# Attention's products in whole float32 instead of three split passes, with a longer ring of weights

**Profile.** The page is one execution under the profiler, slowest core; times in us unless marked ns, Lnnn a source line. Parts: engine busy times, 40 slices in busy tenths (PEclk is TensorE's granted clock), DMA queues, the critical chain, the costliest instruction groups (busy, mean ns, idle before and its releaser), DMA issues.

```text
span 365.4 us, 4254 instructions; the slowest of 8 cores (343.1 to 365.4 us)
## 1 busy us (share of the span) xinstructions
PE 340.2 (93%) x1549; PEld 226.9 (62%) x1549; DVE 183.2 (50%) x273; ACT 178.4 (49%) x283; POOL 4.0 (1%) x18
## 2 busy tenths in 40 slices
PE   5999999999999999999989999999998999996553
PEld 4785777778888888887656666666666433341110
DVE  2966730356532334386869999999954101000000
ACT  4966631376354342595499787788831221110000
POOL 4000000000000000000000000000000000000000
PEclk9886888888888888888899999999999999999998
DMA  7999990000009970089999999999999999999991
GB/s 160 340 322 335 326 290 10 0 0 2 0 12 305 309 273 2 0 255 338 333 341 344 313 321 338 346 342 298 332 345 341 347 292 332 343 349 342 291 346 52
DMA packets 26756, 91.03 MB, mean 249 GB/s; under 512 B 3304, under 2 KB 3664, under 8 KB 26736
## 3 DMA queue, kind: packets, MB, share of 16 engines
q1 hardware_dynamic: 26736, 90.76, 76.1%
HBM read 90.48 MB, written 0.26 MB: 248 GB/s over the span
## 4 chain that ended last, share of the span: by engine, by line
PE 83%; DMA 7%; DVE 5%; ACT 2%; issue 2%; SPq 0%; DVEq 0%; ACTq 0%
PE PS L984 20%; PE PS L985 19%; PE PS L986 19%; PE PS L1262 10%; DMA TOKEN<-in_weights 5%; PE PS L1297 3%; PE PS L1035 3%; PE PS L1091 2%; DVE RAW_LOW L739 2%; PE PS L1120 2%; DMA RAW<-in_weights 1%; PE PS L1282 1%; PE PS L1104 1%; PE PS L1106 1%; ACT HIGH_LOW L499 1%
## 5 line engine op out<-in xcount | busy, mean ns | idle before, releaser
L739 DVE TENSOR_TENSOR RAW_LOW<-RAW,HIGH_LOW 128x1024 fp32r<-128x1024 f32 x65 | 77.4, 1222 | 33.0 <-ACT HIGH_LOW L499 32.8
L499 ACT ACTIVATE HIGH_LOW<-RAW 128x1024 fp32r<-128x1024 f32 x65 | 65.9, 1050 | 15.8 <-PE PS L986 15.7
L984 PE MATMUL PS<-HIGH_LOW,HT 128*80 128x512 f32 x104 | 43.8, 422 | 1.2 <-DVE RAW_LOW L739 1.1
L986 PE MATMUL PS<-HIGH_LOW,HT 128*80 128x512 f32 x104 | 42.1, 404 | 0.0
L984 PE MATMUL PS<-HH,HIGH_LOW 128*128 128x512 f32 x64 | 29.0, 452 | 2.7 <-DVE RAW_LOW L748 2.7
L985 PE MATMUL PS<-RAW_LOW,HT 128*80 128x512 f32 x74 | 30.3, 409 | 0.0
L984 PE MATMUL PS<-HIGH_LOW,HH 128*128 128x512 f32 x64 | 29.0, 453 | 0.0
L986 PE MATMUL PS<-HH,RAW_LOW 128*128 128x512 f32 x64 | 27.8, 434 | 0.0
L985 PE MATMUL PS<-HL,HIGH_LOW 128*128 128x512 f32 x64 | 27.8, 434 | 0.0
L986 PE MATMUL PS<-HIGH_LOW,HL 128*128 128x512 f32 x64 | 27.7, 433 | 0.0
L985 PE MATMUL PS<-RAW_LOW,HH 128*128 128x512 f32 x64 | 27.7, 433 | 0.0
(11 more groups left out here) (186 smaller groups left out, 564.9 us busy)
## 6 DMA issues: line engine op xcount, KB each, us to landing
RAW<-in_weights SPq DMA_DIRECT2D x101, 512.0 KB, 18.3
TOKEN<-in_weights SPq DMA_DIRECT2D x32, 512.0 KB, 19.0
KEY<-in_weights SPq DMA_DIRECT2D x12, 512.0 KB, 18.6
VALUE<-in_weights SPq DMA_DIRECT2D x12, 512.0 KB, 18.6
HIGH<-in_weights SPq DMA_DIRECT2D x6, 512.0 KB, 19.4
XT<-in_x_t SPq DMA_DIRECT2D x8, 256.0 KB, 7.3
RAW<-in_weights SPq DMA_DIRECT2D x6, 256.0 KB, 7.1
XOT<-in_x_q_t SPq DMA_DIRECT2D x1, 320.0 KB, 9.1
```

The source lines that it names most:

```text
L499: nc.scalar.activation(high(name), raw(name), ACT.Copy).then_inc(w_hi, 1)
L739: nc.vector.tensor_tensor(low(name), raw(name), high(name).bitcast(F32), ALU.subtract).then_inc(w_lo, 1)
L984: nc.tensor.matmul(out_, lh, rh, start=start, stop=False)
L986: return nc.tensor.matmul(out_, ll, rh, start=False, stop=stop)
```

**Old kernel.**

- time, median of 3 runs: 368.14 us (367.52 to 368.65)
- profiled execution: time: 367.12 us
- its span, slowest core (core 3): 365.4 us
- spans of the 8 cores: 345.9, 343.9, 362.0, 365.4, 349.3, 343.1, 347.3, 343.8 us
- mean granted TensorE clock of the 8 cores: 0.987, 0.995, 0.908, 0.902, 0.983, 0.999, 0.987, 0.977
- PE busy: 340.2 us (93%)
- DVE busy: 183.2 us (50%)
- ACT busy: 178.4 us (49%)
- DMA: 91.03 MB, mean 249 GB/s
- chain that ended last, core 3: PE 83%, DMA 7%, DVE 5%, ACT 2%, issue 2%

**Reference program.**

```python
def rmsnorm(x, g):
    y = xf * lax.rsqrt(jnp.mean(xf * xf, axis=-1, keepdims=True) + EPS)
    return (y * g).astype(x.dtype)

def stick_breaking_attention(h, w_qkv, q_gain, k_gain, w_o):
    qkv = jnp.einsum('bsd,de->bse', h, w_qkv).reshape(B, S, 3, N_HEADS, HEAD_DIM)
    q, k = rmsnorm(qkv[:, :, 0], q_gain), rmsnorm(qkv[:, :, 1], k_gain)
    ...
        z = jnp.einsum('bhqd,bhkd->bhqk', q_blk, k) * scale
        log_1m = jnp.where(mask, jax.nn.log_sigmoid(-z), 0.0)
        tail = lax.cumsum(log_1m, axis=3, reverse=True) - log_1m
        a = jnp.where(mask, jnp.exp(jax.nn.log_sigmoid(z) + tail), 0.0)
        return jnp.einsum('bhqk,bhkd->bhqd', a, v)
    ...
    return jnp.einsum('bse,ed->bsd', o, w_o)

def reference(...):
    for i in range(2):
        h = rmsnorm(x, mix_norm[i])
        x = x + (stick_breaking_attention(...) if i == 0 else multiscale_pool_mixer(...))
        h = rmsnorm(x, ffn_norm[i])
        x = x + swiglu_ffn(h, ffn_w_gu[i], ffn_w_down[i])
```

**Patch.** Keys, queries, values and the output projection multiply whole float32 tiles. `H` (scaled tokens) replaces `HH` and `HL`, `HTQ` replaces the split of the own tokens, `OT` replaces `OTH` and `OTL`; the splits of attention's weights are gone, and the plans are ordered anew. The ring has 30 slots (two tensors of 15). The six high parts of FFN 0 lie in a room over attention's buffers: four over the tokens, free once all keys and values are done, two over the keys, free once all scores are done. Four items of FFN 0 are split within the plans. The later rooms are KEY 1, VALUE0 2, VALUE1 2 and HIGH 6.

```diff
 PE_PLAN = [
-    ("first",), ("stats",), ("sums", 0), ("q", 0, 0), ("q", 0, 1), ("q", 0, 2), ("q", 0, 3), ("v", 0, 0), ("q", 1, 0),
...
+    ("first",), ("stats",), ("v", 0, 0), ("q", 0, 0), ("q", 0, 1), ("sums", 0), ("v", 0, 1), ("sums", 1), ("k", 3),
+    ("k", 4), ("sums", 2), ("q", 0, 2), ("q", 0, 3), ("v", 0, 2), ("q", 1, 0), ("turn", 0), ("q", 1, 1), ("q", 1, 2),
...
-SPLIT = PLACE["pool", 0]
+SPLIT_FROM, SPLIT = PLACE["gu", 0, 0, 0], PLACE["pool", 0]
...
-RAW_SLOTS, HI_SLOTS = 20, 6
+RING = 15
+RAW_SLOTS, HI_SLOTS = 2 * RING, 6
 
 ROOMS = {
-    "TOKEN": (8, max(USED["k", PAIRS - 1], USED["v", 3, 1])),
-    "KEY": (3, DONE_BEFORE["scores", PAIRS - 1]),
-    "VALUE": (4, DONE_BEFORE["mix", PAIRS - 1]),
+    "KEY": (1, DONE_BEFORE["scores", PAIRS - 1]),
+    "VALUE0": (2, DONE_BEFORE["mix", PAIRS // 2 - 1]),
+    "VALUE1": (2, DONE_BEFORE["mix", PAIRS - 1]),
     "HIGH": (HI_SLOTS, USED[ITEMS[SPLIT - 1]]),
 }
+
+TOKENS_DONE = max(USED["k", PAIRS - 1], USED["v", 3, 1])
+HI_ROOMS = {"TOKEN": (4, TOKENS_DONE), "KEY": (HI_SLOTS - 4, max(TOKENS_DONE, DONE_BEFORE["scores", PAIRS - 1]))}
...
-            HH = sb("HH", [P, KT, SEQ], F32R, attn)
-            HL = sb("HL", [P, KT, SEQ], F32R, attn)
+            H = sb("H", [P, KT, SEQ], where=attn)
...
-            OTH = sb("OTH", [P, PAIRS, OWN], F32R, attn)
-            OTL = sb("OTL", [P, PAIRS, OWN], F32R, attn)
+            OT = sb("OT", [P, PAIRS, OWN], where=attn)
...
+            def tokens(k):
+                dve.wait_ge(xt_loaded[k], 16)
+                nc.vector.tensor_scalar(H[:, k, :], XT[:, k, :], VEC[:, k:k + 1], None, ALU.mult).then_inc(h_done, 1)
...
             def keys(a):
-                wh, wl = item("k", a)
+                weights = whole_item("k", a)
 
                 pe.wait_ge(kn_done, {3: 1, 4: 2}.get(a, a - 1))
                 for k in range(KT):
-                    w = slice(k * P, (k + 1) * P)
-                    mm = passes(keys_bank(a), wh[:, w], wl[:, w], HH[:, k, :], HL[:, k, :], k == 0, k == KT - 1)
+                    mm = nc.tensor.matmul(keys_bank(a), weights[:, k * P:(k + 1) * P], H[:, k, :], start=k == 0, stop=k == KT - 1)
                 mm.then_inc(w_used, 1)
...
             def queries(c, i):
-                wh, wl = item("q", c, i)
+                weights = whole_item("q", c, i)
...
-                    mm = passes(queries_bank(c), h, l, wh[:, w], wl[:, w], k == 0, k == KT - 1)
+                    k = 2 * i + j
+                    mm = nc.tensor.matmul(queries_bank(c), HTQ[:, k, :], weights[:, half(j)], start=k == 0, stop=k == KT - 1)
...
                     for k in range(4 * i, 4 * i + 4):
-                        w = slice((k % 4) * 256, (k % 4 + 1) * 256)
-                        mm = passes(dst, HH[:, k, t], HL[:, k, t], wh[:, :, w], wl[:, :, w], k == 0, k == KT - 1)
+                        mm = nc.tensor.matmul(dst, H[:, k, t], weights[:, :, (k % 4) * 256:(k % 4 + 1) * 256],
+                                              start=k == 0, stop=k == KT - 1)
...
             def output(c, i):
-                wh, wl = item("wo", c, i)
+                weights = whole_item("wo", c, i)
                 if i == 0:
                     pe.wait_ge(kn_done, PAIRS - 1 + c)
-                pe.wait_ge(ol_done, 4 * (i + 1))
+                pe.wait_ge(ot_done, 4 * (i + 1))
                 for j in range(2):
-                    a, w = 2 * i + j, half(j)
-                    mm = passes(output_bank(c), OTH[:, a, :], OTL[:, a, :], wh[:, w], wl[:, w], a == 0, a == PAIRS - 1)
+                    a = 2 * i + j
+                    mm = nc.tensor.matmul(output_bank(c), OT[:, a, :], weights[:, half(j)], start=a == 0, stop=a == PAIRS - 1)
                 mm.then_inc(w_used, 1)
```

More of the change, by code:

```diff
@@ L50 @@
 PE_PLAN = [
-    ("first",), ("stats",), ("sums", 0), ("q", 0, 0), ("q", 0, 1), ("q", 0, 2), ("q", 0, 3), ("v", 0, 0), ("q", 1, 0),
[L52 to L57, removed]
+    ("first",), ("stats",), ("v", 0, 0), ("q", 0, 0), ("q", 0, 1), ("sums", 0), ("v", 0, 1), ("sums", 1), ("k", 3),
+    ("k", 4), ("sums", 2), ("q", 0, 2), ("q", 0, 3), ("v", 0, 2), ("q", 1, 0), ("turn", 0), ("q", 1, 1), ("q", 1, 2),
+    ("scores", 0), ("v", 0, 3), ("q", 1, 3), ("sums", 3), ("v", 1, 0), ("scores", 1), ("tails", 0), ("turn", 1),
+    ("sums", 4), ("k", 5), ("scores", 2), ("mix", 0), ("tails", 1), ("k", 6), ("scores", 3), ("v", 1, 1), ("tails", 2),
+    ("mix", 1), ("sums", 5), ("mix", 2), ("tails", 3), ("sums", 6), ("scores", 4), ("k", 7), ("tails", 4), ("scores", 5),
+    ("v", 1, 2), ("tails", 5), ("scores", 6), ("mix", 3), ("sums", 7), ("v", 1, 3), ("scores", 7), ("tails", 6), ("mix", 4),
+    ("wo", 0, 0), ("mix", 5), ("tails", 7), ("mix", 6), ("wo", 0, 1), ("mix", 7), ("wo", 0, 2), ("wo", 0, 3), ("wo", 1, 0),
     ("wo", 1, 1), ("wo", 1, 2), ("wo", 1, 3),
@@ L62 @@
 ACT_PLAN = [
[9 rows of a table removed]
[L72 to L76, removed]
+    ("const",), ("sq", 0), ("sq", 1), ("sq", 2), ("sq", 3), ("sq", 4), ("sq", 5), ("sq", 6), ("sq", 7), ("qsq",),
+    ("ksq", 0), ("rv",), ("vout", 0, 0), ("ksq", 1), ("rk", 0), ("vout", 0, 1), ("ksq", 2), ("rk", 1), ("ksq", 3),
+    ("rk", 2), ("qsqr", 0), ("rq", 0), ("vout", 0, 2), ("qs", 0), ("log", 0), ("vout", 0, 3), ("qsqr", 1), ("ksq", 4),
+    ("rq", 1), ("rk", 3), ("vout", 1, 0), ("log", 1), ("prob", 0), ("qs", 1), ("rk", 4), ("ksq", 5), ("log", 2),
+    ("mixed", 0), ("prob", 1), ("log", 3), ("vout", 1, 1), ("prob", 2), ("mixed", 1), ("ksq", 6), ("mixed", 2), ("rk", 5),
+    ("prob", 3), ("log", 4), ("rk", 6), ("ksq", 7), ("prob", 4), ("log", 5), ("vout", 1, 2), ("prob", 5), ("log", 6),
+    ("mixed", 3), ("rk", 7), ("vout", 1, 3), ("hi", "gu", 0, 0, 0), ("log", 7), ("prob", 6), ("mixed", 4),
+    ("hi", "gu", 0, 0, 1), ("mixed", 5), ("hi", "gu", 0, 1, 0), ("prob", 7), ("mixed", 6), ("hi", "gu", 0, 1, 1), ("mixed", 7),
 ]
 DVE_PLAN = [
-    ("tl", 0), ("flo", 0, 0), ("tl", 1), ("add", 1), ("flo", 1, 0), ("tl", 2), ("add", 2), ("flo", 2, 0), ("tl", 3),
-    ("add", 3), ("flo", 0, 1), ("tl", 4), ("add", 4), ("flo", 1, 1), ("tl", 5), ("add", 5), ("flo", 2, 1), ("tl", 6),
[7 rows of a table removed]
-    ("mixl", 1), ("soft", 4), ("ms", 7), ("mixl", 2), ("soft", 5), ("kn", 7), ("lo", "wo", 0, 2), ("mixl", 3), ("soft", 6),
-    ("mixl", 4), ("lo", "wo", 0, 3), ("soft", 7), ("mixl", 5), ("lo", "wo", 1, 0), ("lo", "wo", 1, 1), ("mixl", 6),
-    ("lo", "wo", 1, 2), ("lo", "wo", 1, 3), ("mixl", 7),
+    ("tokens", 0), ("tokens", 1), ("add", 1), ("tokens", 2), ("add", 2), ("tokens", 3), ("add", 3), ("tokens", 4), ("add", 4), ("tokens", 5),
+    ("add", 5), ("tokens", 6), ("add", 6), ("tokens", 7), ("add", 7), ("xos",), ("e2own",), ("e2",), ("small",), ("ms", 0),
[4 rows of a table added]
 ]
@@ L164, in slots_of @@
         if name[0] == "v":
-            pairs = [(max(a[0], b[0]), a, b) for a in free for b in free if b[1] == a[1] + 1 and b[1] < min(RAW_SLOTS, count)]
+            pairs = [(max(a[0], b[0]), a, b) for a in free for b in free if b[1] == a[1] + 1 and b[1] < RAW_SLOTS and b[1] % RING]
             _, a, b = min(pairs, key=lambda p: (p[0], p[1][0] + p[2][0], p[1][1]))
@@ L174 @@
 RAW_SLOT, RAW_BEFORE = slots_of(ITEMS, RAW_SLOTS, ROOMS)
-HI_SLOT, HI_BEFORE = slots_of(ITEMS[:SPLIT], HI_SLOTS, {})
+HI_SLOT, HI_BEFORE = slots_of(ITEMS[SPLIT_FROM:SPLIT], 0, HI_ROOMS)
 RAW_TURN = {name: sum(RAW_SLOT[n] == RAW_SLOT[name] for n in ITEMS[:i]) for i, name in enumerate(ITEMS)}
 def can_split(name, before, lag):
-    return HI_BEFORE[name] is None or USED[HI_BEFORE[name]] < USED[before] - lag
+    return HI_BEFORE[name] in HI_ROOMS or USED[HI_BEFORE[name]] < USED[before] - lag
 def build(nc, xt_in, xq_t_in, xq_in, xown_in, vec_in, rows_in, mask_in, table_in, w_in, out):
@@ L218, in build @@
             XSQUARES = sb("XSQUARES", [OWN, D], where=squares)
+        with ExitStack() as start:
+            HTQ = sb("HTQ", [P, KT, OWN], where=start)
         HT = sb("HT", [P, KT, TWO], F32R)
@@ L229, in build @@
         SCALE = sb("SCALE", [P, HALF])
[L231 to L234, removed]
+        RAW, WL = zip(*[slots(f"RAW{n}", RING) for n in range(2)])
+        ROOM_RAW, ROOM_LOW = {}, {}
         with ExitStack() as attn:
-            HH = sb("HH", [P, KT, SEQ], F32R, attn)
-            HL = sb("HL", [P, KT, SEQ], F32R, attn)
+            H = sb("H", [P, KT, SEQ], where=attn)
             with ExitStack() as start:
@@ L261, in build @@
             QT = sb("QT", [P, PAIRS, OWN, 2], where=attn)
-            OTH = sb("OTH", [P, PAIRS, OWN], F32R, attn)
-            OTL = sb("OTL", [P, PAIRS, OWN], F32R, attn)
+            OT = sb("OT", [P, PAIRS, OWN], where=attn)
         with ExitStack() as later:
-            for room in ("TOKEN", "KEY", "VALUE"):
+            ROOM_RAW["HIGH"], WH = slots("HIGH", HI_SLOTS, later)
+            for room in ("KEY", "VALUE0", "VALUE1"):
                 ROOM_RAW[room], ROOM_LOW[room] = slots(room, ROOMS[room][0], later)
@@ L284, in raw_slot @@
             if s < RAW_SLOTS:
```

(116 more changed lines are left out.)

**Outcome.** Slower: a run takes 4.4% more time than it did.

The changed kernel took 392.47 us (median of 6 runs, 383.46 to 393.91) against 367.94 us for the kernel before (6 runs, 367.39 to 370.35). The ratio is 1.0441 with a 95% interval of 1.0391 to 1.0491: slower.

The account below looks back on a forecast made before the run. TensorE was taken to bound attention, the weights' DMA the end. Adding 34 us, less 5 hidden and 6 removed, moved FFN 0 from 168.5 to near 191 us; with the DMA wait nearly gone, 360 us followed, range 353 to 387 us.

Parts of the forecast that it names:

- the low clock would go: In attention, cores 2 and 3 would leave clock 0.81, since whole products in FFN 1 ran 20 us at 1.00.
- the time forecast for the full clock: End of the kernel with all cores at core 5's clock: 357 to 358 us, 360 us with skew between cores.
- The cost of the longer product: In attention, 160 whole products each take 0.21 us more than split ones at full clock, 34 us in all.
- early waits: At attention's start, the 24 first products hide about 5 us of the added cost in splitting waits and early loads.
- vanished splitting waits: Around the output projection and ahead of FFN 0, removed waits for splitting give back an estimated 6 us.
- The gift of the ring: Late weights' DMA: about 32 items instead of about 20 held by FFN 0's end, so the 19 us wait nearly goes.
- The way to the other side: Cores 2 and 3 stay at 0.81, products cost 0.26 us more each, end about 386 us; slower was given 0.37.

**Why the prediction was wrong.**

**Main cause.** A whole float32 product of 128 x 512 takes 0.86 us at full clock and 1.05 us at a granted clock of 0.81; the three passes that it replaces take 0.68 and 0.79 us. There are 160 of them, in the stretch in which TensorE sets the pace. With only this edit the old kernel went from 351.22 to 372.89 us on one chip; on another, with three passes in the new order and ring the kernel took 343.11 us where the old one took 356.4 us and the change 361 to 364 us. On the chip of the prediction this put FFN 0 29.7 us later on the slowest core, and the end 26.7 us later. The Trainium skill (FP8 and Floating Point Precision, TensorE Precision Notes) states that true float32 makes four passes through the array. At a clock of 0.81 the trace agrees: 1.05 us is four times the 0.26 us of one pass; at full clock it is a little less than four times, 0.86 against 0.23 us. Four rounded passes in place of each whole product were not measured, so that the number of passes makes the difference rests on these times.

**The step that failed** was that the low clock would go. It was said that cores 2 and 3 had attention at 0.81, that FFN 1's whole products kept TensorE busy for 20 us at clock 1.00, and that therefore all cores of the changed kernel would be at the clock of core 5, which had 1.00. In the profiled run all eight cores had attention at 0.81, and four of them most of FFN 1 as well; in the other runs on that chip the mean clock of every core lay between 0.88 and 0.92. Twenty undisturbed microseconds of another stage did not speak for 160 us of this one. What held the clock down on that chip stays open.

**A second fault under it**: the time forecast for the full clock, 360 us, was set against 368 us, a time that cores at 0.81 had made. At the full clock the kernel before takes 351 to 356 us, and the six cores of its first profile that had that clock in attention pointed there, with spans of 343.1 to 349.3 us where the two slow ones had 362.0 and 365.4 us. Like with like, the same sums gave a slower kernel at either clock. On a chip that left the clock up the change took 360.87 and 363.96 us, ratio 1.019 (1.0068 to 1.0312): the time of the forecast and the opposite sign.

**The cost of the longer product** came out right in sum and not in its terms. The forecast was 34 us at full clock, of which 5 us hide behind early waits and 6 us come back from vanished splitting waits: FFN 0 at 191 instead of 168.5 us. Measured on cores without a new wait it starts at 190.6 to 192.0 us. But three passes take 0.68 us and not the estimated 0.64 us, so the 160 products cost about 28 us, and only about 5 us of that, not 11, were hidden or given back. The stretch right ahead of FFN 0 in which the chain runs through ScalarE's and VectorE's splits is still there: about 7 us before (161.6 to 168.5 us on core 5) and after (183.7 to 190.6 us on core 0). The forecast did not have the wait for the gain rows, which on other cores came on top, on core 5 with 6.3 us (4.4 us, and 1.9 us at half clock behind it).

**The gift of the ring** had the right cause and the wrong size. It was said that core 3 stands 19.43 us for a transfer and that this wait nearly goes. The 19.43 us are the time of that transfer from issue to landing; TensorE stood 11.4 us in all for the weights of FFN 1 on that core, and 12.5 us on core 5. With the longer ring 1.4 us of this are left at full clock, and 11 us come back. With the ring of the change set back from 30 to 20 slots the waits are 16.3 us and the kernel 17.6 us slower. Where FFN 1 ran at 0.81 only 2.3 us came back.

**The way to the other side** was drawn with its time, 386 us, for a clock of 0.81 on cores 2 and 3. Measured were 383.46 to 393.91 us. It left out that FFN 1 can run at 0.81 too: that last stretch takes 71.8 us there and 60.6 us at full clock (core 6, 313.75 to 374.34 us), and runs in which every core had a mean clock of at least 0.90 took 383.46 to 385.45 us; the others, with cores below 0.90, took 391.99 to 393.91 us.

**What to carry to other kernels.**

Price a product at the clock of the cores that set the time, from rows at that clock, before counting what the removed splits free on engines that nobody waits for: here a split in three rounded passes is a quarter cheaper on TensorE than one whole float32 product at a clock of 0.81 (0.79 and 1.05 us) and a fifth at full clock (0.68 and 0.86 us). When the slowest core is slow by its clock, compare the new kernel with the old one at each clock, since a forecast at full clock against a measured time at a low one invents a gain. Read what a late transfer costs from the waits of the engine (11.4 us here), not from the transfer's piece of the chain (19.43 us). The deeper ring paid here because the DMA idled early and was waited for late; its worth ends at TensorE's own work.

**What the runs showed of the hardware.**

- The kernel alone does not decide the granted clock of 0.81; it differs with the chip and from run to run. On the first chip the old kernel had it on cores 2 and 3 of one die, and the changed one on all eight, with a mean of at most 0.921 on every core in each of its runs. Of the kernel before only one run there has its cores on record, so whether the change drew the other six down is open. On a second chip the kernel before with whole products alone showed 1.00 on all eight cores from 60 to 80 us, TensorE busy without a gap, and so did the change on a third, where in other runs of either kernel two to four cores fell. The Trainium skill (TensorE: Matmul & The Clock Gate, Seeing it yourself) tells of a peak-current limiter that takes a whole die to 13/16 of 2.4 GHz when three of its cores run dense matmuls. The level agrees, 0.81; that it takes the whole die does not agree with the first chip's kernel before, where cores 0 and 1 had 1.00 from 60 to 80 us beside 2 and 3 at 0.81, nor does its condition of three cores with the eight at 1.00.
- The same page says that operands of zero do not trip the limiter. On the chips of those runs real tokens did not trip it either (360.87 and 363.96 us real, 360.41 us zero), so the runs neither bear this out nor contradict it. Why the first chip held all eight cores down under the change is not shown by any run.
- In the changed kernel on the first chip the clock rose on all eight cores between 174 and 178 us, with TensorE busy 2.00 of 2.00 us on either side of it. In the kernel before it rose on cores 2 and 3 between 178 and 180 us, TensorE busy 2.00 of 2.00 us as well. Windows of core 0 of the changed kernel:

```profile
174.00:176.00 2.00, 2.00 (x6) 0.79 (x5) 0.00 (x0) 0.00 (x0) 0.00 (x0) 0.81 0.00 0
176.00:178.00 2.00, 2.00 (x13) 1.52 (x12) 0.00 (x0) 0.72 (x2) 0.00 (x0) 1.00 0.00 0
```
